# First attention of a two-block kernel: values held as weights, results written turned, probabilities scaled before they are turned

**Trace summary.** How to read it: one execution, slowest core, us unless ns; L and a number is a source line. 1 busy time by engine, 2 the same in 40 slices (tenths; PEclk the granted TensorE clock), 3 DMA queues, 4 the chain that set the end, 5 groups by cost and what they waited for, 6 DMA issues and landing times.

```text
span 1918.9 us, 25148 instructions
## 1 busy us (share of the span) xinstructions
PE 1861.2 (97%) x10216; PEld 1117.5 (58%) x10216; DVE 907.2 (47%) x1598; ACT 582.4 (30%) x861; POOL 87.9 (5%) x120
## 2 busy tenths in 40 slices
PE   8999999999999999999999999999999999999998
PEld 5877883333333333333333333797988887878886
DVE  6754565323333233233232332676665555566544
ACT  4554441111111111111111110644444444555432
POOL 2310000000000000000000000020410000000000
PEclk9999999999999999999999999999999999999999
DMA  6452399999999999999999999432235455436452
GB/s 254 176 210 110 123 371 370 432 430 431 432 430 432 432 432 432 432 432 431 432 431 432 431 429 420 175 132 88 91 132 199 152 200 184 143 133 240 155 205 79
DMA packets 80179, 560.10 MB, mean 292 GB/s; under 512 B 3552, under 2 KB 8032, under 8 KB 64224
## 3 DMA queue, kind: packets, MB, share of 16 engines
q1 hardware_dynamic: 77136, 551.60, 70.6%
q10 hardware_dynamic: 2960, 7.30, 1.2%
HBM read 557.85 MB, written 1.05 MB: 291 GB/s over the span
## 4 chain that ended last, share of the span: by engine, by line
PE 71%; DMA 19%; DVE 4%; ACT 3%; issue 2%; POOL 1%; SPq 0%; ACTq 0%; POOLq 0%; DVEq 0%
PE ps L1338 13%; PE ps L983 11%; DMA ring<-in_w_gate_up_dram 11%; PE ps L985 11%; PE ps L984 11%; PE ps L1375 8%; DMA arena<-in_w_gate_up_dram 8%; PE ps L1268 2%; PE ps L1280 2%; PE ps L1002 1%; PE ps L1607 1%; DVE arena L2927 1%; PE ps L1357 1%; PE ps L1484 1%; PE ps L1024 1%
## 5 line engine op out<-in xcount | busy, mean ns | idle before, releaser
L1338 PE MATMUL ps<-ring,arena 128*64 128x512 f32 x1216 | 275.5, 607 | 12.8 <-DMA ring<-in_w_gate_up_dram 12.8
L2781 DVE TENSOR_SCALAR arena<-ps 128x512 f32<-128x512 f32 x32 | 22.1, 691 | 515.1 <-PE ps L1338 515.1
L2320 DVE TENSOR_TENSOR split_w<-ring,split_w 128x1024 fp32r<-128x1024 f32 (+2 forms) x176 | 203.4, 1201 | 83.6 <-ACT split_w L2114 83.1
L983 PE MATMUL ps<-split_w,act_parts 128*128 128x512 f32 (+1 forms) x544 | 210.7, 387 | 2.0 <-issue 1.0
L985 PE MATMUL ps<-split_w,act_parts 128*128 128x512 f32 (+1 forms) x544 | 206.0, 379 | 0.0
L984 PE MATMUL ps<-split_w,act_parts 128*128 128x512 f32 (+1 forms) x544 | 205.6, 378 | 0.0
L2114 ACT ACTIVATE split_w<-ring 128x1024 fp32r<-128x1024 f32 (+2 forms) x176 | 171.6, 1032 | 110.0 <-PE ps L985 110.0
L1338 PE MATMUL ps<-arena 128*64 128x512 f32 x832 | 189.4, 608 | 9.7 <-DMA arena<-in_w_gate_up_dram 9.4
L1338 PEld LDWEIGHTS ps<-ring,arena 128*64 128x64 f32 x1216 | 86.2, 139 | 190.1 <-issue 167.8
L1996 ACT ACTIVATE arena<-arena 128x512 f32<-128x512 f32 x32 | 20.2, 630 | 455.5 <-DVE arena L2781 455.5
L1375 PE MATMUL ps<-ring,arena 128*64 128x512 f32 x640 | 141.8, 595 | 0.1
(11 more groups left out here) (385 smaller groups left out, 2738.2 us busy)
## 6 DMA issues: line engine op xcount, KB each, us to landing
ring<-in_w_gate_up_dram SPq DMA_DIRECT2D x34, 4096.0 KB, 37.1
arena<-in_w_gate_up_dram SPq DMA_DIRECT2D x22, 4096.0 KB, 36.9
ring<-in_w_down_rows_dram SPq DMA_DIRECT2D x17, 4096.0 KB, 39.0
ring<-in_f_w_dram SPq DMA_DIRECT2D x28, 2048.0 KB, 8.1
arena<-in_w_down_rows_dram SPq DMA_DIRECT2D x11, 4096.0 KB, 38.9
ring<-in_w_in_rows_dram SPq DMA_DIRECT2D x13, 2048.0 KB, 7.9
arena<-in_w_gate_up_dram SPq DMA_DIRECT2D x8, 2048.0 KB, 15.7
ring<-in_w_gate_up_dram SPq DMA_DIRECT2D x8, 2048.0 KB, 17.9
```

The lines of the kernel that those rows point to most:

```text
L983: pe.matmul(dst, lh, rh, start=start, stop=False)
L1338: mm = pe.matmul(ps[half, bank, :], xeT[:, 2 * c + j, :], w[:, j, col:col + 512], start=False, stop=(c == 3 and j == 1), skip_group_check= ...
L2320: dve.tensor_tensor(part_place(load, 1, k, n)[:, s_, :], raw_place(load, k, n)[:, s_, :], part_place(load, 0, k, n)[:, s_, :], ALU.subtract)\
L2781: dve.tensor_scalar(gate_c, ps[:, 1, :], 7.0, None, ALU.min).then_inc(m_clipped, 1)
```

**Old kernel.**

| | before |
|---|---|
| median of 3 runs | 1916.62 us (1916.56 to 1918.82) |
| profiled execution, its own time | 1920.79 us |
| span of the profile | 1918.9 us, granted clock 0.99 |
| TensorE busy, whole span | 1861.2 us (97%) |
| VectorE / ScalarE busy, whole span | 907.2 us (47%) / 582.4 us (30%) |
| 110 to 156 us: TensorE / VectorE / ScalarE busy | 44.45 / 22.11 / 25.23 us |
| 156 to 236 us: TensorE / VectorE / ScalarE busy | 80.00 / 36.95 / 34.32 us |
| 236 to 262 us: TensorE / VectorE / ScalarE busy | 24.75 / 20.70 / 16.04 us |
| DMA share in these three stretches | 0.48 / 0.32 / 0.89 |

**Reference program.**

```python
# a: q, k, v of 3 groups x 8 heads x 64; group g attends with dilation 1, 4, 16
for gi, (window, dil) in enumerate(((128, 1), (512, 4), (2048, 16))):
    og, lg = dilated_window_attention(qg, kg, qkv_a[:, :, 2, gi], window, dil)
    outs.append(og); lses.append(lg)
wts = softmax(stack(lses), axis=0)
o_a = sum(wts[..., None] * stack(outs), axis=0)      # 256 x 512
# b: 8 query heads share 2 key/value heads, dense
p = softmax(einsum('bkgqe,bkse->bkgqs', qblk, kt) * SCALE)
o_b = einsum('bkgqs,bkse->bkgqe', p, vt)             # 256 x 512
merged = gates[:, :, 0] * (o_a @ w_proj_a) + gates[:, :, 1] * (o_b @ w_proj_b)
x = x + merged @ w_out
x = x + moe_ffn(rmsnorm(x, norm_ffn_g))              # top 4 of 32 experts
```

**Change tried.**

- The weighted sum holds the values as weights (128 keys x 64) and streams the turned probabilities, so that the result comes out turned, head by head on 64 partitions, and is copied straight into a turned buffer. The turns of the results after the last unit are gone.
- The division by the sums moves ahead: VectorE scales the probabilities by the reciprocal before they are turned, and turning waits for that.
- In attention a the scores of the second class are stored with groups 1 and 2 exchanged (the mask likewise), so that the class keys form whole 128-wide columns. They are turned by whole 128 x 128 turns, six for a unit, instead of four and eight small products, and weighted 128 deep, 64 queries at a time. The values of groups 1 and 2 are stored to match: group 1 by two ScalarE copies of 64 partitions, group 2 by two VectorE copies.
- At each event TensorE now does scores, then weighting, then turning; scores of attention b wait for the exponentials of the unit before.
- The high and low split of the turned results runs at the last two events, from SBUF. One weight load that waited for the final turns now waits for that split. The rows of one projection matrix are reordered on the host.

```diff
 def scores(u):
-                    if u >= 2:
-                        pe.wait_ge(o_ready, u - 1)
+                    if u:
+                        pe.wait_ge(probs_ready, u)
...
-                                mm = pe.matmul(ps[CLASS * a:CLASS * a + CLASS, 3 + e, keys_of(g)],
+                                mm = pe.matmul(ps[CLASS * a:CLASS * a + CLASS, 3 + e,
+                                                  keys_of(NG - g if a else g)],
...
 def turn_probs(u):
-                pe.wait_ge(probs_ready, u + 1)
+                pe.wait_ge(probs_scaled, u + 1)
...
                     for e in range(2):
-                        for j in range(2):
-                            pe.transpose(ps[:, 6 + e, j * P:(j + 1) * P],
-                                         probs_a[:, e, j * P:(j + 1) * P], ident)
-                    for e in range(2):
-                        for g in range(1, NG):
-                            for a in range(2):
-                                own = slice(CLASS * a, CLASS * a + CLASS)
-                                mm = pe.matmul(ps[own, 6 + e, keys_of(g)],
-                                               probs_a[own, e, keys_of(g)], ident[own, own],
-                                               start=True, stop=True, skip_group_check=True)
+                        for j in range(KEYS // P):
+                            mm = pe.transpose(ps[:, 6 + e, j * P:(j + 1) * P],
+                                              probs_a[:, e, j * P:(j + 1) * P], ident)
...
 def weighted(u):
+                into = o_turned(u)
+                head_rows = (slice(0, 64), slice(64, P))
                 if u < PAIR_UNITS:
-                    pe.wait_ge(probs_ready, u + 2)
                     pe.wait_ge(v_ready, 2)
-                    for kv in range(2):
-                        for kt in range(2):
+                    for kt in range(2):
+                        for kv, own in enumerate(head_rows):
                             j = 2 * kv + kt
-                            mm = pe.matmul(ps[:, 5, S + 64 * kv:S + 64 * kv + 64],
-                                           probsT[:, j * P:(j + 1) * P],
-                                           v_b[:, kt, 64 * kv:64 * kv + 64],
-                                           start=(kt == 0), stop=(kt == 1))
+                            mm = pe.matmul(into[own], v_b[:, kt, own], probsT[:, j * P:(j + 1) * P],
+                                           start=(kt == 0), stop=(kt == 1), skip_group_check=True)
                 else:
...
-                    for e in range(2):
-                        for kt in range(2):
-                            pe.matmul(ps[:, 5, out_at[e]], probsT_a[:, e, kt * P:(kt + 1) * P],
-                                      v_a[:, kt, v_at[e]], start=(kt == 0), stop=False,
-                                      skip_group_check=True)
-                        for g in range(1, NG):
-                            for a in range(2):
-                                own = slice(CLASS * a, CLASS * a + CLASS)
-                                mm = pe.matmul(ps[own, 5, out_at[e]], probsT_a[own, e, keys_of(g)],
-                                               v_groups[own, g, v_at[e]], start=False,
-                                               stop=(g == NG - 1), skip_group_check=True)
+                    for kt in range(2):
+                        for e, own in enumerate(head_rows):
+                            pe.matmul(into[own], v_a[:, kt, v_at[e]],
+                                      probsT_a[:, e, kt * P:(kt + 1) * P],
+                                      start=(kt == 0), stop=False, skip_group_check=True)
+                    for a in range(2):
+                        of_class = slice(CLASS * a, CLASS * a + CLASS)
+                        v_class = v_a[:, tile, 512 + 512 * a:1024 + 512 * a]
+                        for e, own in enumerate(head_rows):
+                            mm = pe.matmul(into[own, of_class], v_class[:, v_at[e]],
+                                           probsT_a[:, e, S + CLASS * a:S + CLASS * a + CLASS],
+                                           start=False, stop=True, skip_group_check=True)
...
 TensorE at an attend event
+                    if i < UNITS:
+                        scores(i)
                     if 0 <= i - 2 < UNITS:
                         weighted(i - 2)
                     if 0 <= i - 1 < UNITS:
                         turn_probs(i - 1)
-                    if i < UNITS:
-                        scores(i)
-            pe.wait_ge(o_ready, UNITS)
-            for b, o in enumerate((o_b, o_a)):
-                for tile in range(NT):
-                    for j in range(4):
-                        mm = pe.transpose(ps[:, 4 + 2 * b + tile, j * P:(j + 1) * P],
-                                          o[:, tile, j * P:(j + 1) * P], ident)
-                    mm.then_inc(o_turned, 1)
...
 VectorE at an attend event
                     u = i - 1
                     if 0 <= u < UNITS:
                         dve.wait_ge(probs_ready, u + 1)
-                        if u >= 2:
-                            dve.wait_ge(o_ready, u - 1)
-                        inverted[u] = step.on(dve.reciprocal(inv_sum[:, 2 * (u % 2):2 * (u % 2) + 2],
-                                                          psum_[:, 0:2]))
+                        if u:
+                            dve.wait_ge(probs_scaled, u)
+                        n = step.on(dve.reciprocal(inv_sum, psum_[:, 0:2]))
+                        after(n)
+                        for k in range(2):
+                            own = probs[:, k * S:(k + 1) * S] if u < PAIR_UNITS else probs_a[:, k]
+                            ins = dve.tensor_scalar(own, own, inv_sum[:, k:k + 1], None, ALU.mult)
+                        ins.then_inc(probs_scaled, 1)
+
+                    def place_o(u):
+
+                        dve.wait_ge(pv_done, u + 1)
+                        dve.tensor_copy(o_place(u), o_turned(u)).then_inc(o_ready, 1)
+
+                    if i >= PAIR_UNITS:
+                        place_o(i - 2)
...
+                    if 2 <= i < PAIR_UNITS:
+                        place_o(i - 2)
+                    if i in (V_SWAPPED, V_SWAPPED + 2):
+                        tile = (i - V_SWAPPED) // 2
+                        g = LAST_V - 1 + tile
+                        dve.wait_ge(gemm_ready, g + 1)
+                        for half in range(2):
+                            dst = v_a[64 - 64 * half:P - 64 * half, tile, 512 + 512 * half:][:, 0:512]
+                            ins = dve.tensor_copy(dst, ps[64 * half:64 * half + 64, g % GB, :])
+                        ins.then_inc(gemm_free[g % GB], 1)
```

More of the change, by code:

```diff
@@ L88, in shape_constants @@
     same_16 = np.tile(t[:, None] // 16 % 4 == t[None, 0:64] // 16, (NT, 1))
-    mask_a = tiled(np.concatenate([np.where(near, 0.0, NEG), np.zeros((S, 64)),
-                                   np.where(same_16, 0.0, NEG)], 1))
+    own = np.stack([np.zeros((S, 64)), np.where(same_16, 0.0, NEG)], 1)
+    second = (np.arange(S) % P >= CLASS)[:, None, None]
+    own = np.where(second, own[:, ::-1], own).reshape(S, 2 * CLASS)
+    mask_a = tiled(np.concatenate([np.where(near, 0.0, NEG), own], 1))
     back = (order[:, None] == np.arange(S)[None, :]) * 1.0
@@ L168 @@
 LAST_V = 2 * 10 + 1
+V_SWAPPED = TIMELINE[TIMELINE.index(("half", 10, 0, 1)) + 1][1]
 GB = 3
@@ L520, in program @@
         probs_a, probsT_a = (ap.rearrange("p (e n) -> p e n", e=2) for ap in (probs, probsT))
-        o_a, o_b = area(9216, NT, 512), area(12288, NT, 512)
+        oT_a, oT_b = area(9216, 4, S), area(12288, 4, S)
         squares = area(13312, 2, 512)
@@ L541, in program @@
         psum_ = small[:, 52:54]
-        inv_sum = small[:, 54:58]
+        inv_sum = small[:, 54:56]
         ones_col = small[:, 58:59]
@@ L565, in program @@
         v_ready, gates_ready = sem("v_ready"), sem("gates_ready")
[L566 to L569, removed]
+        scores_ready, peak_ready, probs_ready, probs_scaled, probs_turned, pt_act, pv_done, o_ready = map(
+            sem, ("scores_ready", "peak_ready", "probs_ready", "probs_scaled", "probs_turned",
+                  "pt_act", "pv_done", "o_ready"))
+        oT_ready, merged_ready = map(sem, ("oT_ready", "merged_ready"))
         v_step, a_step, p_step = sem("vector_step"), sem("scalar_step"), sem("pool_step")
@@ L751, in everyone, with o_turned, o_place @@
             return bass.AP(t[name].tensor, at, [[0, P], [1, n]])
+        def o_turned(u):
+            return ps[:, 7, 0:P] if u < PAIR_UNITS - 1 else ps[:, 5, S:S + P]
+        def o_place(u):
+            oT, (pair, tile) = (oT_b, divmod(u, 2)) if u < PAIR_UNITS else \
+                (oT_a, divmod(u - PAIR_UNITS, 2))
+            return oT[:, pair, tile * P:(tile + 1) * P]
         def read_out(engine, g):
@@ L810, in _ @@
             load(OUT_LOAD, w_out3[:, :, 0:512])
-            sync.wait_ge(o_turned, 4)
```

(49 more changed lines are left out.)

**Estimate beforehand.** TensorE, busy for all 80.00 us between 156 and 236 us, was taken as the bound. Attention a 7.6, attention b 1, less 1 around VectorE's copies, plus 2.4 for final turns: 10 us saved, 1906.5 us, between 1901 and 1913.

**After the run.** About level: a run takes 0.15% more time than it did.

The changed kernel takes 1920.52 us (median of 20 runs, 1917.88 to 1923.44) against 1917.17 us before (20 runs, 1916.05 to 1919.48): a ratio of 1.0015, 95% interval 1.0009 to 1.0021. It is slower, by 3.35 us in the medians. The profiled executions hide this: the one of after took 1919.26 us, the one of before 1920.79 us, so the stage is compared here, not the spans.

A forecast was written before the change was run, and what follows sets the result against it.

The forecast's parts named there:

- the 3.2 us saved there: Attention b, eight steps: weighted sum from 1.00 to 0.6 us each; 1 us expected to remain after the wait for scaling.
- a full saving: Attention a, per step: weighted sum 1.2 us instead of 1.83, turns 0.32 less; 0.95 together, 7.6 us over eight.
- 2.4 for the final turns: After the last attention unit: turns of the results vanish, from 235.68 to the next product at 238.10, 2.4 us saved.
- both prices: Attention a, per step: 1.2 us for the new weighted sum, 0.87 us for six whole turns at 0.145 each.
- The named way to a slower kernel: Both attentions: half-width loads cost 0.12 us, attention b waits; 8.7 lost against 2.6 + 2.4 gained, 1920.3 us; slower: chance 0.06.
- time won or lost here reaches the end: Attention stretch, 156 to 236 us: TensorE is busy throughout and later loads move ahead with it, so the saving passes through.

**Why the prediction was wrong.**

It forecast 1906.5 us, 10 us faster; the kernel became 3.35 us slower.

**The main cause.** TensorE waits 18.4 us, in fifteen of the sixteen attention units, for VectorE to scale the probabilities, because VectorE's order has the scaling behind the weight splits. With only that scaling moved ahead of the splits the kernel takes 1902.68 us, 17.8 us less than the changed kernel and 13.7 less than the kernel before. With the scaling left out, the first projection product comes no sooner after the first scores of attention b (107.75 us) than with the scaling moved (107.77 us), so it is its place that costs and not its work. And the kernel before, made to turn its probabilities only behind the reciprocal that it already had at that place, loses 18.7 us.

**The step that failed.** The prediction saw the mechanism in attention b only: a weight split of VectorE from 132.47 to 133.70 would delay the scaling, and eat about 2.2 of the 3.2 us saved there; these waits came to 4.0 us. For attention a it wrote a full saving, 0.95 us a step, and no wait. There the waits are 14.4 of the 18.4 us. In attention a VectorE runs two splits and a gate addition between the exponentials and the scaling, and the second split waits for a ScalarE cast that itself waits for the gate addition: in one event the exponentials end at 181.55 and the scaling starts at 187.30. The rows for this were there to read. In the trace of the kernel before, the event that turns at 185.68 us has its second split from 185.42 to 186.65, so a turn that needs VectorE behind that split cannot start on time. The sum asked for each stage what TensorE saves; it asked only for one of two what the new wait ends on.

```profile
185.42 1.23 DVE L2361 TENSOR_TENSOR split_w<-ring,split_w 128x1024 fp32r<-128x1024 f32 x1 [1.61 <-ACT split_w L1839]
...
185.68 0.66 PE L1075 MATMUL ps<-base,arena 128*128 128x128 f32 x4
```

**The savings were undersized.** The prediction had 7.6 us for attention a, 3.2 for b before any wait, and 2.4 for the final turns: 13.2 in all. With the scaling moved out of the way, the stretch from the first scores of attention b to the first projection product shrinks from 126.72 to 107.77 us: 18.95. An event of attention a falls from 9.63 to 8.13 us (1.50 instead of 0.95), one of b from 5.25 to 4.55 (0.70 instead of 0.4).

In attention a both prices were too high: there the weighted sum takes 0.82 us, not 1.2, and six turns take 0.63 us, 0.105 each and not 0.145. In attention b the price of the new weighted sum was right (0.59 us where 0.6 was forecast), but the old one was misread: 1.00 us is the length of its eight overlapping instructions, and from their start to the next (132.29 to 133.13) it is 0.84 us. What more than made up for that is a wait that the prediction left out. In the kernel before, in five events of attention b, TensorE stood about 0.3 us ahead of its scores until VectorE, behind a weight split, had placed a result (1.5 us in all). In the changed kernel the scores do not wait for that. Of the 0.70 us of an event, 0.25 is then the weighted sum, 0.30 this wait, and the rest is not assigned. The kernel before, then the one with the scaling moved:

```profile
133.13 0.61 PE L1070 MATMUL ps<-base,arena 128*128 128x128 f32 x4
133.61 0.28 DVE L2496 TENSOR_TENSOR arena<-ps,small 128x128 f32<-128x128 f32 x1
...
134.04 0.70 PE L1045 MATMUL ps<-arena 64*128 64x256 f32 x4 [0.30 <-DVE arena L2496]
```

```profile
131.68 0.66 PE L1106 MATMUL ps<-arena 128*64 128x128 f32 x8
132.27 0.66 PE L1085 MATMUL ps<-base,arena 128*128 128x128 f32 x4
```

The Trainium skill, page "TensorE: Matmul & The Clock Gate", section "LDWEIGHTS (loading the stationary operand)", says that a weight load's time goes by its columns and not by its depth (its rows). The traces nearly agree: a load of 128 columns lasts 184 ns at a depth of 64 and 192 ns at 128, one of 64 columns 134 and 136 ns (medians; the last one from the changed kernel, the others from the kernel before). How much of the saving comes from the loads was not shown, for what is streamed past them changed too.

**The named way to a slower kernel had the right sign and the wrong terms.** It charged instructions with narrow loads as much as those with wide ones (0.12 us), where eight of them took 0.59 us, and a wait of 1 us in each unit of attention b, where the waits came to 4.0 us in all; it too had none in attention a. Its total, 1920.3 us, is near the measured 1920.5 by accident.

**From the waits to the time.** Between the changed kernel and the one with the scaling moved, the stretches from the first scores to the first projection product differ by 128.58 - 107.77 = 20.8 us: 18.4 are waits, 1.4 are the clock (0.65 for the 4 us from 228, about the end of the longest wait), 1.0 is not assigned. Against the kernel before, the changed kernel is 1.14 us late at the first projection product (239.24 and 238.10) and 2.3 us late at the first expert products (297.1 and 294.8). In the trace of the changed kernel the clock stands at 0.57 from 292 to 296 us, worth 4 x 0.43 = 1.7 us, where it was 1.00 before. The same fall stands in the kernel before with the added wait (0.57 from 308 to 312 us) and not where the scaling was moved (1.00 from 274 to 282 us); what brings it about was not shown. Nor was what makes 2.3 us into 3.35 at the end. The other way round, the kernel with the scaling moved arrives 13.8 us ahead of the one before at the first expert products, not 19: the projection then waits 3.3 us for the splits of its weights, and the clock falls behind that (0.65 from 224 to 228 us).

The part of the forecast that held is that time won or lost here reaches the end: 13.8 us at the first expert products became 13.7 in the whole.

**What to carry to other kernels.**

When a change moves a small operation onto a path where another engine now waits for it, line up the whole order of its new engine in every stage that uses it: what matters is when that engine gets to the operation, and not its length (here 0.9 us of work came 5.6 us late). Put it right behind what produces its input, in a gap the engine spends waiting anyway: in that place the same work cost nothing up to the projection. VectorE and ScalarE run in strict order, as the Trainium skill, page "TensorE: Matmul & The Clock Gate", section "Architectural detail: the array is 16× 32×32, not 1× 128×128", says. The trace of the changed kernel agrees for VectorE: the reciprocal whose input was ready at 181.55 ran at 187.11, behind everything issued ahead of it. An engine that is busy about half of its time (VectorE, 43.63 of the 80 us from 156 to 236) can still be the one that a loop turns on.

**What the runs showed of the hardware.**

Short waits may cost twice. In the kernel before with the added wait, no wait of TensorE in the attentions was over 1.23 us. From 212 to 216 us TensorE was busy for 2.77 of 4 us, and behind the wait that ended at 215.90 us the granted clock was 0.53 for 4 us and 0.62 for the next 4; from 217 to 222 us it was 0.50, the lower of its two levels (1.2 of 2.4 GHz). Such falls in the attentions came to 5.1 of this kernel's 18.7 us. Four waits of that run lasted 1.20 to 1.23 us, and the clock fell behind two of them; in the changed kernel a wait of 2.00 us (until 188.11) had no fall behind it. So the length of a wait alone doesn't tell whether the clock will drop. In the changed kernel it also fell to 0.57 from 292 to 296 us, with TensorE busy for all 4 us and for 3.87 of the 4 before; why is open.
